# Step sizes of a Mamba-2 scan projected with the gate's tiles instead of in matmuls of their own

### What is the reference?

```python
h = rmsnorm(x, norm_g)                       # x: 2048 x 1024 on each core
proj = jnp.einsum('bsd,dc->bsc', h, w_in)
(a_h, a_b, a_c, a_z, s_z, s_x, s_b, s_c, s_dt,      # s_z: 384 columns, s_dt: 6 columns
 c_qa, c_kv, c_kr, c_z) = jnp.split(proj, split_at, axis=-1)
...
dt = jax.nn.softplus(s_dt + dt_bias)         # the scan's step sizes, one for each of 6 heads
a = -jnp.exp(a_log)
la = (dt * a)                                # then its cumulative sum in chunks of 128
xd = xh * dt[..., None]
...
y = y * jax.nn.silu(s_z)                     # the scan's gate
```

### What was edited?

The six columns of the step sizes follow the gate's 384 in the weight matrix. The weights of the gate are loaded with 390 columns, and the gate's matmuls compute 390. ScalarE copies the six extra columns of each chunk out of the bank ahead of the gate's SiLU. The bias is added by VectorE at the end of the convolution, in place. The 128 matmuls after step 3 of branch A and their weight tile are gone. In the low-rank stage the three matmuls of the cumulative sum stand behind the projections of block 0, and `dt_cs` behind block 0's rotary key.

```diff
@@ tensor, branch_a
-                    if it == 3:
-                        on.wait_ge(*load_wdt.at())
-                        on.wait_ge(*rstd_ok.at(l, 3))
-                        for c in range(16):
-                            for kc in range(8):
-                                ins = pe.matmul(ps[7][:, c * 6:(c + 1) * 6], lhsT=XN(c // 4, kc, c % 4 * 128, 128),
-                                                rhs=wdt[:, l * 48 + kc * 6:l * 48 + (kc + 1) * 6], start=kc == 0, stop=kc == 7)
-                        ins.then_inc(*dt_mm.did(l))
@@ tensor, turn0
-                        on.wait_ge(*dt_dve.at(l, "dt"))
+                        on.wait_ge(*rstd_ok.at(l, 3, "ln"))
@@ tensor, gate_z
-                    ins = pe.matmul(ps[4 + c % 2][:, 0:384], lhsT=XN(c // 4, kc, c % 4 * 128, 128), rhs=W(ZW, kc, 0, 384),
+                    ins = pe.matmul(ps[4 + c % 2][:, 0:390], lhsT=XN(c // 4, kc, c % 4 * 128, 128), rhs=W(ZW, kc, 0, 390),
@@ tensor, lora
                     proj(q[0], s, 0, 128, tb).then_inc(*c_mm.did(l, tb, 0))
                     proj(q[1], s, 128, 128, tb).then_inc(*c_mm.did(l, tb, 1))
                     if tb == 0:
-                        on.wait_ge(*dt_dve.at(l, "la"))
-                        on.wait_ge(*bk_ok.at(l, 15))
-                        pe.matmul(ps[7][:, 0:96], lhsT=tri_f, rhs=SM["la"], start=True, stop=True)
-                        pe.matmul(ps[7][:, 96:192], lhsT=ones_f, rhs=SM["la"], start=True, stop=True)
-                        pe.matmul(ps[7][0:96, 192:320], lhsT=SM["la"], rhs=tri_f, start=True, stop=True).then_inc(*cs_mm.did(l))
                         on.wait_ge(*z_act.at(l, 15))
...
                     proj(5, s, 384, 64, tb).then_inc(*c_mm.did(l, tb, 3))
+                    if tb == 0:
+                        on.wait_ge(*dt_dve.at(l, "la"))
+                        on.wait_ge(*bk_ok.at(l, 15))
+                        pe.matmul(ps[7][:, 0:96], lhsT=tri_f, rhs=SM["la"], start=True, stop=True)
+                        pe.matmul(ps[7][:, 96:192], lhsT=ones_f, rhs=SM["la"], start=True, stop=True)
+                        pe.matmul(ps[7][0:96, 192:320], lhsT=SM["la"], rhs=tri_f, start=True, stop=True).then_inc(*cs_mm.did(l))
@@ scalar, gate_z
                 on.wait_ge(*z_mm.at(l, c))
+                act.activation(out=SM["dt"][:, c * 6:(c + 1) * 6], in_=ps[4 + c % 2][:, 384:390],
+                               func=AF.Copy).then_inc(*(dt_raw.did(l) if c == 15 else dt_raw.did(l, c)))
                 act.activation(out=SZ(c), in_=ps[4 + c % 2][:, 0:384], func=AF.Silu).then_inc(*z_act.did(l, c))
@@ vector, conv
-                    if n == 1:
-                        on.wait_ge(*dt_mm.at(l))
-                        dve.tensor_tensor(out=SM["dt"].rearrange("p (c h) -> p c h", c=16),
-                                          in0=ps[7][:, 0:96].rearrange("p (c h) -> p c h", c=16),
-                                          in1=rowb[:, l * 18:l * 18 + 6].unsqueeze(1).to_broadcast([128, 16, 6]),
-                                          op=ALU.add).then_inc(*dt_dve.did(l, "dt"))
...
                 btok(l, 15)
+                on.wait_ge(*dt_raw.at(l))
+                dve.tensor_tensor(out=SM["dt"].rearrange("p (c h) -> p c h", c=16),
+                                  in0=SM["dt"].rearrange("p (c h) -> p c h", c=16),
+                                  in1=rowb[:, l * 18:l * 18 + 6].unsqueeze(1).to_broadcast([128, 16, 6]),
+                                  op=ALU.add).then_inc(*dt_dve.did(l, "dt"))
@@ vector, lora
                     if tb == 0:
-                        dt_cs(l)
                         on.wait_ge(*rope_act.at())
                         on.wait_ge(*rope_dve.at("one"))
...
                     dve.tensor_tensor(out=MC["KT"][32:64, tb * 512:(tb + 1) * 512], in0=MC["g"][0:32, :], in1=MC["e"][0:32, :],
                                       op=ALU.add).then_inc(*c_dve.did(l, tb, "k"))
+                    if tb == 0:
+                        dt_cs(l)
@@ gpsimd
-                ring_load(ZW, win_d[l][:, 1920:2304], 384, l, "Z")
+                ring_load(ZW, win_d[l][:, 1920:2310], 390, l, "Z")
```

More of the change, by code:

```diff
@@ L90, in build @@
     fin_d = dram("fin_g", [128, 8], F32)
-    wdt_d = dram("w_dt", [128, L * 48], F32)
     cf_d = dram("cf", [128, 515], F32)
@@ L113, in build @@
         rowb = sb("rowb_sb", [128, L * 18], F32)
-        wdt = sb("wdt_sb", [128, L * 48], BF16)
         cf = sb("cf_sb", [128, 515], F32)
@@ L187, in build @@
         load_small = sig("load_small")
-        load_wdt = sig("load_wdt")
         load_d1 = sig("load_d1")
@@ L194, in build @@
         pA, a_act, a_dve = sig("projA"), sig("gateA"), sig("convA")
-        dt_mm, dt_act, dt_dve, cs_mm = sig("dt_mm"), sig("dt_act"), sig("dt_dve"), sig("cs_mm")
+        dt_raw, dt_act, dt_dve, cs_mm = sig("dt_raw"), sig("dt_act"), sig("dt_dve"), sig("cs_mm")
         cv_mm, cv_act, cv_dve, cv_out = sig("conv_mm"), sig("conv_evac"), sig("conv_taps"), sig("conv_silu")
@@ L211, in build @@
         o_mm, o_dve = sig("out_mm"), sig("resid")
-        sigs = [load_c, load_cb, load_posf, *[s for r in load_x for s in r], *load_ring, load_small, load_wdt, load_d1, load_pos, stored,
-                sq_ok, sq_sum, nsum, rstd_ok, xn_ok, pA, a_act, a_dve, dt_mm, dt_act, dt_dve, cs_mm, cv_mm, cv_act, cv_dve, cv_out,
+        sigs = [load_c, load_cb, load_posf, *[s for r in load_x for s in r], *load_ring, load_small, load_d1, load_pos, stored,
+                sq_ok, sq_sum, nsum, rstd_ok, xn_ok, pA, a_act, a_dve, dt_raw, dt_act, dt_dve, cs_mm, cv_mm, cv_act, cv_dve, cv_out,
                 tr0_mm, xs_ok, bk_ok, z_mm, z_act, rows_st, rows_ok, load_ck, xd_ok, t_ok, dm_mm, cb_mm, ssd_mm, dl_ok, gn_act, y_turn, yb_ok, g_ok, yv_ok, mt_ok,
@@ L1420, in gpsimd @@
             ring_load(A0, win_d[0][:, 0:512], 512, 0, "A", 0)
-            pool.dma_start(out=wdt[:, :], in_=wdt_d).then_inc(*load_wdt.dma())
             pool.dma_start(out=posf_d, in_=pos_d).then_inc(*load_posf.dma())
@@ L1549, in _pack @@
         w_kv[:, :, h * 64:(h + 1) * 64] = w_kvb[:, :, h * 128 + 64:(h + 1) * 128]
-    w_dt = np.ascontiguousarray(w_in_p[:, :, 2304:2310].reshape(L, 8, 128, 6).transpose(2, 0, 1, 3).reshape(128, L * 48))
     vecs = np.zeros((L, 128, NV), f)
@@ L1594, in _pack @@
     shared = {"ck": ck, "w_in": w_in_p, "w_out": np.ascontiguousarray(np.asarray(inputs["w_out"], f)), "w_qb": w_qb_p,
-              "w_dt": w_dt, "w_kk": w_kk, "w_kv": w_kv, "vecs": vecs, "rowv": rowv, "fin_g": fin, "cf": cfm, "cb": cbm}
+              "w_kk": w_kk, "w_kv": w_kv, "vecs": vecs, "rowv": rowv, "fin_g": fin, "cf": cfm, "cb": cbm}
     x = np.asarray(inputs["x"], f)
```

### What does the profiler show before the change?

One profiled execution on the slowest core, in us unless ns is written; L12 is line 12 of the kernel. 1 busy time (PEld: TensorE's weight loads), 2 busy tenths in 40 slices (PEclk: granted clock), 3 DMA queues, 4 the chain that ended last, 5 costly groups with the idle time before them and its releaser, 6 DMA issues.

```text
span 933.3 us, 17764 instructions; the slowest of 8 cores (925.6 to 933.3 us)
## 1 busy us (share of the span) xinstructions
PE 807.1 (86%) x5926; PEld 439.9 (47%) x5926; DVE 581.4 (62%) x896; ACT 584.1 (63%) x1030; POOL 252.4 (27%) x268
## 2 busy tenths in 40 slices
PE   1689988998977799999999997999897679999995
PEld 0235444543544466665444544544355346666442
DVE  0389665857479455553677566585648935654487
ACT  2572266666369899995431136666547989999343
POOL 1010000018778500004630000003869830000460
PEclk9999989999987799999999999999996979999998
DMA  8985202030000096005980220211000039300046
GB/s 164 271 107 80 35 1 40 1 57 1 1 2 1 22 213 220 3 1 102 256 166 5 34 35 1 40 24 34 0 2 1 1 78 234 143 1 3 1 147 214
DMA packets 46210, 63.98 MB, mean 69 GB/s; under 512 B 5318, under 2 KB 25338, under 8 KB 46042
## 3 DMA queue, kind: packets, MB, share of 16 engines
q1 hardware_dynamic: 25034, 43.52, 15.5%
q0 software_dynamic: 20224, 18.99, 14.6%
q10 hardware_dynamic: 864, 0.35, 0.1%
HBM read 64.74 MB, written 17.45 MB: 88 GB/s over the span
## 4 chain that ended last, share of the span: by engine, by line
PE 65%; DVE 11%; ACT 10%; issue 9%; POOL 2%; DMA 2%; SPq 1%; DVEq 0%; ACTq 0%; POOLq 0%
PE psa L392 20%; PE psa L763 11%; PE psa L698 8%; PE psa L652 4%; PE psa L718 4%; PE psa L512 4%; PE psa L415 2%; ACT xn_sb L886 2%; DMA xT_sb<-xT 2%; PE psa L681 2%; DVE scr_sb L1074 2%; DVE xn_sb L1233 1%; PE psa L686 1%; PE psa L495 1%; PE psa L543 1%
## 5 line engine op out<-in xcount | busy, mean ns | idle before, releaser
L392 PE MATMUL psa<-xn_sb,ring 128*128 128x512 bf16 (+1 forms) x1112 | 253.4, 385 | 1.8 <-ACT scr_sb L838 1.8
L392 PEld LDWEIGHTS psa<-xn_sb,ring 128*128 128x128 bf16 (+1 forms) x1112 | 110.1, 100 | 133.9 <-issue 14.2
L886 ACT ACTIVATE xn_sb<-psa 128x1024 bf16<-128x1024 f32 (+2 forms) x160 | 138.2, 894 | 6.7 <-PE psa L718 1.6
L1324 POOL DMA_DIRECT2D ring<-w_in x14 | 12.5, 896 | 425.5 <-PE psa L392 273.1
L1074 DVE SCALAR_TENSOR_TENSOR scr_sb<-scr_sb,vec_sb 128x1024 f32<-128x1024 f32 x72 | 92.1, 1284 | 36.2 <-ACT scr_sb L838 31.2
L792 ACT ACTIVATE xn_sb<-xT_sb 128x512 bf16<-128x512 f32 x96 | 58.7, 627 | 86.5 <-DVE xT_sb L1288 70.1
L886 ACT ACTIVATE ring<-psa 128x1024 bf16<-128x1024 f32 (+1 forms) x80 | 71.6, 895 | 4.2 <-PE psa L718 1.5
L698 PE MATMUL psa<-xn_sb,scr_sb 128*128 128x512 bf16 (+1 forms) x240 | 66.9, 360 | 4.9 <-ACT xn_sb L886 2.0
L698 PE MATMUL psa<-xn_sb,ring 128*128 128x512 bf16 (+1 forms) x240 | 64.3, 346 | 4.5 <-DVE xn_sb L1233 1.6
L1031 DVE SCALAR_TENSOR_TENSOR xn_sb<-xT_sb,vec_sb,scr_sb 128x512 bf16<-128x512 f32 x64 | 45.6, 773 | 34.5 <-ACT scr_sb L801 34.2
L1288 DVE TENSOR_TENSOR xT_sb<-xT_sb,psa 128x512 f32<-128x512 f32 x64 | 43.3, 683 | 36.3 <-PE psa L763 36.3
(11 more groups left out here) (190 smaller groups left out, 1545.0 us busy)
## 6 DMA issues: line engine op xcount, KB each, us to landing
xT_sb<-xT SPq DMA_DIRECT2D x64, 256.0 KB, 13.4
x1T<-xT_sb SPq DMA_DIRECT2D x32, 256.0 KB, 6.9
xT_sb<-x1T SPq DMA_DIRECT2D x32, 256.0 KB, 13.0
outT<-xT_sb SPq DMA_DIRECT2D x32, 256.0 KB, 2.4
ring<-w_in POOLq DMA_DIRECT2D x6, 1024.0 KB, 19.3
ring<-w_in POOLq DMA_DIRECT2D x6, 768.0 KB, 6.8
ring<-w_out POOLq DMA_DIRECT2D x2, 1024.0 KB, 17.9
scr_sb<-w_out POOLq DMA_DIRECT2D x4, 512.0 KB, 27.6
```

What stands on the lines that cost most here:

```text
L392: ins = pe.matmul(ps[psi][0:m, :], lhsT=W(s, kc, c0, m), rhs=XN(tb, kc), start=kc == 0, stop=kc == 7)
L886: act.activation(out=PT(p)[:, 0:w], in_=psa[:, scores_in(p):scores_in(p) + w], func=AF.Exp, scale=scale).then_inc(*p_act.did(l, p))
```

### What were the times without the change?

| | |
|---|---|
| time, median of 3 runs | 931.83 us (930.51 to 932.73) |
| the profiled execution's own time | 934.83 us |
| its span on the slowest core | 933.3 us |
| spans of the 8 cores | 925.6 to 933.3 us |
| TensorE busy | 807.1 us (86%) |
| VectorE busy | 581.4 us (62%) |
| ScalarE busy | 584.1 us (63%) |
| GpSimd busy | 252.4 us (27%) |
| TensorE's share of the chain that ended last | 65% |
| VectorE's and ScalarE's shares of it | 11% and 10% |

### What did the forecast say?

TensorE was taken to bound the kernel where the 128 small matmuls stand. 931.8 - 7.8 (branch A) + 0.8 (gate's extra work) + 6.4 (low-rank stages) = 931.2 us, no change likeliest; range 927.8 to 934.5 us.

### What happened to the run time?

Change in run time: +0.71%.

| | before | changed |
|---|---|---|
| median time | 932.28 us (6 runs) | 940.88 us (6 runs) |
| ratio to before | | 1.0071, 95% interval 1.0051 to 1.0090 |
| the profiled execution's own time | 934.83 us | 941.15 us |
| its span | 933.3 us | 939.6 us |
| small matmuls for the step sizes | 2 x 128 | none |

The change made the kernel slower by 0.7%, some 6.6 us by the ratio; the two medians lie 8.6 us apart, the spans of the two profiled executions 6.3 us. (One of the six runs of the changed kernel, at 961.13 us, had the cores of one die at a lower clock and is not in the ratio.)

The account below looks back on a forecast made before the run.

Parts of the forecast that it names:

- The gain of branch A: Branch A, both layers: removing the 128 small matmuls gives 3.2 us each, plus 1.4 us of clock in layer 0; 7.8 us.
- The price of the low-rank stage: Low-rank stage: VectorE's later cumulative-sum chain delays block 1; 2.7 us of stall plus 0.5 us of clock, 3.2 us a layer.
- The forecast of the stall: Low-rank stage, ahead of block 1: bank 7 is free at about 205.7 us instead of 202.70, so TensorE stalls 3.0 us.
- The term for the lower clock: Low-rank stage: a clock that falls in the stall ahead of block 1 adds 0.5 us on average.
- the belief that slack takes up 0.3 us of the stall: Low-rank stage: ScalarE and VectorE have little slack in block 1, so about 2.7 of 3.0 us reach the stage's end.
- The extra work in the gate's tiles: Gate: six more columns on 128 matmuls, 0.3 us; three ScalarE copies on the chain, 0.1 us each; bias add -0.2; +0.4 a layer.
- The strongest way to slower: Low-rank stages: clock falls in both stalls for eight large matmuls, each costs 4.5 us, giving 934 us; slower overall 0.23.

### Why was the prediction wrong?

The forecast was 931.2 us, no change, in a range of 927.8 to 934.5 us; measured were 940.88 us. The main cause of the measured slowdown is the move of the cumulative sum behind the rotary key of the low-rank stage's first block (block 0). VectorE then frees bank 7 late, TensorE idles 3.00 us ahead of block 1 in each layer, matmuls later in the stage run at the lower clock, and the two low-rank stages grow by 9.8 us. With the sum put back and all else of the change kept, the kernel took 930.22 us, 0.36% less than before; with only the move made in the kernel before, it became 1.31% slower.

- **The gain of branch A, forecast 7.8 us, was 3.2 us. This step failed.** It took the 128 small matmuls (3.2 us a layer) as a gain wherever the chain of waits runs through them, and added 1.4 us of clock in layer 0. In layer 1 it held: branch A fell from 56.8 to 53.5 us. In layer 0 the way from branch A's step 3 to the low-rank stage stayed the same (124.2 and 124.3 us). VectorE builds the rotary table there, 11.4 us in one piece, and only afterwards reads step 4's banks, which TensorE needs again in step 6. Before the change it was about 1.7 us ahead of TensorE's need in step 6, by an estimate from the traces, so no more than that could be gained. With 3.2 us of matmuls and 1.4 us of low clock taken off TensorE's way there, it waited 3.04 us for VectorE and then ran at a mean granted clock of 0.68 for 5.3 us, which took the rest. With the table built in two parts this wait was gone and the changed kernel took 4.2 us less.
- **The price of the low-rank stage, forecast 3.2 us a layer, was 5.3 and 4.5 us. The mechanism was right and its size too small.** The forecast of the stall was exact: 3.0 us, bank 7 free at about 205.7 us, measured 3.00 us and 205.65 us. The term for the lower clock, 0.5 us on average, had no row behind it and was too small, and the belief that slack takes up 0.3 us of the stall found no support: the stages grew by more than stall and clock together. In layer 0 block 1's 32 matmuls took 1.7 us longer; in layer 1 block 3's took 1.3 us longer than at the higher clock. With the wait for the bank moved behind a projection that doesn't need it, the stages came down to 40.0 and 40.3 us and the kernel to 937.11 us.
- **The extra work in the gate's tiles, forecast 0.4 us a layer, was right in sum.** Layer 1's convolution grew by 0.5 us. A copy of six columns took 0.18 us on ScalarE, where 0.1 us was assumed.
- **The strongest way to slower** was the lower clock behind both stalls, which gave 934 us. It is part of what happened: such a spell came behind the stall in layer 0, in layer 1 only two blocks later. It didn't reach the measured time, since the lost gain of layer 0 was not in it.

The errors add up: 4.6 us of gain that wasn't there and 3.4 us of cost more, together 8.0 us, from 931.2 to 939.2 us. The median was 940.88 us; 931.8 us times the measured ratio is 938.4 us.

The Trainium skill, "TensorE: Matmul & The Clock Gate", section "Wait — 56ns, not 53.3ns?", says that the spacing of matmuls never falls below about 25 ns however few columns they have. The trace agrees: 128 matmuls of 6 columns took 3.22 us in layer 0 and 3.18 us in layer 1, 25.2 and 24.8 ns each. On the end of a wide matmul six columns cost a tenth of that: sixteen matmuls took 2.76 us with 384 columns and 2.80 us with 390, 2.5 ns more each. This part of the change was sound.

### What carries over to other kernels?

An engine that is on the chain of waits without a break is what limits the kernel there, but the chain doesn't say by how much. When a piece is removed from it, look for the engine that frees its banks next and measure how long ahead it is (here about 1.7 us, against 4.6 us hoped for): the gain up to that point is capped by that lead. Where a one-off block of work stands on a helper engine, splitting it can be worth more than the removed piece (here 4.2 us against 3.2 us in that layer). And keep an operation that releases a bank in a stretch where its engine would be idle anyway (here 4.11 us); moved behind later work it costs whoever waits for the bank its delay less the lead it had (here 5.7 us less 2.7 us, the stall of 3.0 us), and can cost the clock on top.

### What did the runs show of the hardware?

The same stall of 3.00 us ahead of the same 32 matmuls (block 1 of the low-rank stage) had two outcomes. In layer 0 of the changed kernel the mean granted clock was 0.62 over the next 4.5 us (205.8 to 210.3 us) and the matmuls took 8.87 us; in layer 1 it stayed at 1.00 and they took 7.18 us. With the move alone made in the kernel before it was the other way round, 7.18 us in layer 0 and 8.87 us in layer 1, and with the rotary table split the clock fell in both layers. The Trainium skill, "TensorE: Matmul & The Clock Gate", section "What's actually happening", says that the clock gate goes by how busy the engine has been recently, with 1.2 and 2.4 GHz as its two levels. The rows agree on the levels: at a granted clock of 0.50 five matmuls of 512 columns took 2.13 us, 0.43 us each, and at 1.00 they took 0.216 us each. A price for the clock behind a stall of this length has to be a range, here 0 to 1.7 us (it was paid in four of these six stalls), and not a mean. A spell that spares one block can also come in a later one, as in block 3 of the changed kernel's layer 1.

The clock also fell while TensorE was busy: in layer 0 of the kernel before it was 0.93 during the 128 small matmuls and 0.71 in the 5 us behind them, though the engine's busy time filled the whole stretch. In layer 1 the same 128 were followed by 27.66 us at the higher clock. In the kernel with the move alone, which keeps the small matmuls, the 128 large ones behind them took 29.04 and 29.34 us. Without the small ones the clock in that stretch of layer 0 was 1.00. Why it falls behind them in three of four cases is not shown.
